# Four feed-forward blocks with three pairs of tiles each by seven block products

### Which function is being tuned?

```python
def swiglu(h, w_in, w_out):
    gate, up = jnp.split(h @ w_in, 2, axis=-1)
    return (jax.nn.silu(gate) * up) @ w_out
...
        x = x + 0.5 * swiglu(rms_norm(x, ffn_norm[l, 0]), ffn_w_in[l, 0], ffn_w_out[l, 0])
...
        x = x + 0.5 * swiglu(rms_norm(x, ffn_norm[l, 1]), ffn_w_in[l, 1], ffn_w_out[l, 1])
        if l == N_A_LAYERS - 1:
            k_sh, v_sh = shared_kv(x, kv_norm, w_kv, k_norm)
```

### Which lines change?

A pair of tiles (512 gate and 512 up columns) can be taken as a product of two 2 x 2 block matrices: the halves of the tokens by the halves of the contraction, and the halves of the contraction by gate and up. Of the 11 tiles of each block, the pairs (2, 3), (5, 6) and (8, 9) are formed by seven block products of 12 matmuls (`wide_products`) in place of eight; tiles 0, 1, 4, 7 and 10 stay as they were. Sums of weight blocks are formed by an accumulating DMA on the GpSimd queue (`t1`, `t3`) and on VectorE (`t2`, `t4`); sums of token blocks are formed once per block (`token_sums`, `token_rest`); partial results are combined on VectorE (`partial`). The blocks have raw buffers of their own (`wide_raw`), the third feed-forward block another set. The loops over tiles become straight code. The second half of the keys is turned at the end of the key and value stage, and scaled by VectorE in the third feed-forward block (`keys_out_dve`).

```diff
+WIDE_FFNS = (0, 1, 2, 3)
...
+FFN_UNITS = {f: [("R", i) for i in range(FTILES)] if f not in WIDE_FFNS else
+             [("R", 0), ("R", 1), ("S", 2), ("R", 4), ("S", 5), ("R", 7), ("S", 8), ("R", 10)] for f in range(4)}
...
+        def wide_buffers(b11, t3, b21, b22, t1):
+
+            return {"b11": b11, "t2": b11, "t4": b11, "t3": t3, "b21": b21, "b22": b22, "t1": t1}
+        wide_raw = {f: wide_buffers(bigs(0), bigs(1), bigs(2), bigs(3), hf_flat) for f in (0, 1, 3)}
+        wide_raw[2] = wide_buffers(bigs(2), bigs(3), bigs(4), hf_flat, aux[:, 0:SLOTW])
+        WIDE_HOME = {"t1": 0, "b11": 1, "t3": 2, "b22": 3, "b21": 4}
+        WIDE_SOURCE = {"t1": (0, 1), "b11": (0, 0), "t3": (0, 1), "b22": (1, 1), "b21": (1, 0)}
+        WIDE_ADDED = {"t1": (0, 0), "t3": (1, 1)}
+        WIDE_SUMS = {"t2": 1, "t4": 2}
...
+        def wide_pool(pool, f, tiles):
+
+            for tile in tiles:
+                for step in ("t1", "t3"):
+                    wide_landed(pool, step, f, tile)
+                    pool.dma_start(wide_raw[f][step].rearrange("p (k c) -> p k c", k=4),
+                                   wide_block(f, tile, *WIDE_ADDED[step]), accum_op=ALU.add)                        .then_inc(S(f"{step}_added"), 16)
+
+        def wide_summed(eng, step, f, tile):
+            eng.wait_ge(S("wide_sum"), EARLIER["wide_sum"] + 2 * wide_number(f, tile) + WIDE_SUMS[step])
...
+                def ring(kind, i):
+                    n = SLOT[f, kind, i]
+                    last = max(m for m in range(n % WRING, n, WRING) if slot_loads(m))
+                    sp.wait_ge(S("w_lo"), last + 1)
+                    if kind == "o":
...
+                def wide(block, i):
+                    if i == 2:
+                        sp.wait_ge(S("slot_done"), base + (f in (0, 2)))
+                    else:
+                        sp.wait_ge(S("w_lo"), SLOT[f, "t4" if block == "b11" else block, i - 3] + 1)
+                        if block == "t1":
+                            wide_summed(sp, "t2", f, i - 3)
+                    sp.dma_start(wide_raw[f][block].rearrange("p (k c) -> p k c", k=4), wide_block(f, i, *WIDE_SOURCE[block]))                      .then_inc(S(f"wide_loaded{WIDE_HOME[block]}"), 16)
+                ring("g0", 1)
+                ring("g1", 1)
+                ring("o", 0)
+                wide("t1", 2)
+                wide("b11", 2)
+                wide("b22", 2)
+                wide("t3", 2)
+                wide("b21", 2)
+                for i in (2, 5, 8):
+                    ring("o", i - 1)
+                    ring("g0", i + 2)
+                    ring("g1", i + 2)
+                    if i < 8:
+                        wide("t1", i + 3)
+                        wide("t3", i + 3)
+                    ring("o", i)
+                    if i < 8:
+                        ring("o", i + 1)
+                        wide("b11", i + 3)
+                        wide("b22", i + 3)
+                        wide("b21", i + 3)
+                ring("o", FTILES - 2)
+                ring("o", FTILES - 1)
...
         def split_hi(act, n, i, loaded):
-            act.wait_ge(S(f"w_loaded{i}"), loaded)
+            if isinstance(n, int) and n in FFN_SLOT and not slot_loads(n):
+                f, step, tile = FFN_SLOT[n]
+                if step in WIDE_SUMS:
+                    wide_summed(act, step, f, tile)
+                elif step in WIDE_ADDED:
+                    wide_added(act, step, f, tile)
+                else:
+                    wide_landed(act, step, f, tile)
+            else:
+                act.wait_ge(S(f"w_loaded{i}"), loaded)
...
+            def block(tile, step, b, a_hi, a_lo, start, stop):
+
+                n = SLOT[f, step, tile]
+                pe.wait_ge(S("w_lo"), n + 1)
+                wh, wl = (w[n % WRING][:, :].rearrange("p (k c) -> p k c", k=4) for w in (w_hi, w_lo))
+                for k in range(4):
+                    for m, (a, w) in enumerate(((a_hi, wh), (a_hi, wl), (a_lo, wh))):
+                        mm = pe.matmul(bank[b][:, :], a[:, k, :], w[:, k, :], start=(start and k == 0 and m == 0),
+                                       stop=(stop and k == 3 and m == 2), skip_group_check=True)
+                mm.then_inc(S("slot_done"), 1)
+
+            def of_tokens(tt, half):
+                return [a[:, 4 * half:4 * half + 4, tt * P:(tt + 1) * P] for a in (hh, hl)]
+
+            def of_sums(i):
+                return [t.rearrange("p (s k t) -> p s k t", s=4, k=4)[:, i, :, :] for t in token_parts[f]]
+
+            def wide_products(tile):
+
+                w = wide_number(f, tile)
+
+                def summed(count):
+                    pe.wait_ge(S("ffn_sum"), EARLIER["ffn_sum"] + 5 * w + count)
+                block(tile, "b11", 0, *of_tokens(0, 0), True, False)
+                pe.wait_ge(S("token_sum"), EARLIER["token_sum"] + WIDE_FFNS.index(f) + 1)
+                block(tile, "t1", 3, *of_sums(0), True, False)
+                block(tile, "t2", 1, *of_sums(1), True, False)
+                n = SLOT[f, "o", tile - 1]
+                down_wait(n, tile - 1)
+                for part in range(4):
+                    mm = down(n, n % WRING, False, False, part)
+                mm.then_inc(S("slot_done"), 1)
+                summed(1)
+                block(tile, "t3", 1, *of_sums(2), False, False)
+                pe.wait_ge(S("gate_copy"), EARLIER["gate_copy"] + w + 1)
+                block(tile, "b21", 0, *of_tokens(0, 1), False, True)
+                summed(2)
+                block(tile, "t4", 1, *of_tokens(1, 1), False, True)
+                summed(3)
+                block(tile, "b22", 3, *of_sums(3), False, True)
+
+            def wide_turn(tile):
+
+                pe.wait_ge(S("ffn_mult"), FTILES * f + tile + 2)
+                for q in range(2):
+                    for a in range(2):
+                        for tt in range(TT):
+                            mm = pe.transpose(bank[1 + 2 * q][:, a * T + tt * P:a * T + (tt + 1) * P],
+                                              wide_up[tt][:, (2 * q + a) * P:(2 * q + a + 1) * P], ident[:, :])
+                    mm.then_inc(S("ffn_turned"), 1)
+
+            def wide_down(tile):
+
+                n = SLOT[f, "o", tile]
+                down_wait(n, tile)
+                for part in range(4):
+                    mm = down(n, n % WRING, False, False, part, tile)
+                mm.then_inc(S("slot_done"), 1)
+
+            def ordinary_products(tile):
+
+                n = SLOT[f, "g0", tile]
+                gate_up(n, 0, n % WRING, (0, 2))
+                wide_turn(tile - 2)
+                gate_up(n + 1, 1, (n + 1) % WRING, (0, 2))
+                wide_down(tile - 2)
+                wide_down(tile - 1)
+                turn_act(tile, 2)
...
+            if f in WIDE_FFNS:
+                for tile in (2, 5, 8):
+                    wide_products(tile)
+                    if tile < 8:
+                        ordinary_products(tile + 2)
+                n = SLOT[f, "g0", FTILES - 1]
+                gate_up(n, 0, n % WRING, (0, 2))
+                wide_turn(8)
+                gate_up(n + 1, 1, (n + 1) % WRING, (0, 2))
+                wide_down(8)
+                n += 1
+                down_wait(n + 2, FTILES - 2)
+                if f == 3:
+                    turn_residual(0)
+                    turn_residual(1)
...
+            def gate_copy(tile):
+
+                act.wait_ge(S("slot_done"), SLOT[f, "b11", tile] + 1)
+                act.activation(wide_silu[1], bank[0][:, :], ACT.Copy).then_inc(S("gate_copy"), 1)
+
+            def wide_silu_out(tile, tt):
+
+                if tt == 0:
+                    act.wait_ge(S("slot_done"), SLOT[f, "b21", tile] + 1)
+                    act.activation(wide_silu[0], bank[0][:, :], ACT.Silu, scale=rms_column[:, 0:1]).then_inc(S("ffn_silu"), 1)
+                else:
+                    act.wait_ge(S("ffn_sum"), EARLIER["ffn_sum"] + 5 * wide_number(f, tile) + 4)
+                    act.activation(wide_silu[1], wide_silu[1], ACT.Silu, scale=rms_column[:, 1:2]).then_inc(S("ffn_silu"), 1)
+
+            def wide_round(tile):
+
+                for q in range(2):
+                    act.wait_ge(S("ffn_turned"), FTILES * f + tile + q + 1)
+                    act.activation(wide_act[f][0][q], bank[1 + 2 * q][:, :], ACT.Copy)\
+                       .then_inc(S("ffn_act_hi"), 1)
...
+            if f in WIDE_FFNS:
+                for k in range(KT):
+                    a = act.activation(fm(token_flat)[:, k, :], xf[:, k, :], ACT.Copy, scale=col(GAIN[norm], k))
+                a.then_inc(S("token_sum_hi"), 1)
...
+            if f in WIDE_FFNS:
+                act.wait_ge(S("token_sum_hi"), EARLIER["token_sum_hi"] + 3 * WIDE_FFNS.index(f) + 2)
+                act.activation(token_parts[f][0], token_sum_flat, ACT.Copy).then_inc(S("token_sum_hi"), 1)
...
+            if f in WIDE_FFNS:
+                for tile in (2, 5, 8):
```

(231 more changed lines are left out.)

65 lines of the change are left out of this document (42 added, 23 removed).

### What does the profiler show before the change?

How to read it: one execution, slowest core, us unless ns; L and a number is a source line. 1 busy time by engine, 2 the same in 40 slices (tenths; PEclk the granted TensorE clock), 3 DMA queues, 4 the chain that set the end, 5 groups by cost and what they waited for, 6 DMA issues and landing times.

```text
span 2090.6 us, 30419 instructions
## 1 busy us (share of the span) xinstructions
PE 1896.9 (91%) x11687; PEld 1386.2 (66%) x11687; DVE 1322.3 (63%) x2197; ACT 809.0 (39%) x1285; POOL 605.2 (29%) x650
## 2 busy tenths in 40 slices
PE   7999888898777777789999998999999999989999
PEld 4997854443222222238888888888887888778887
DVE  4877796776677667556546675465547554676454
ACT  3336333222212211115445473354345434575443
POOL 1000267777777777742000004240000000020000
PEclk9999999999999999999999999999999999999999
DMA  9983599999999999997553330056555555415553
GB/s 354 355 292 95 181 349 407 409 409 409 409 409 409 409 409 406 409 349 226 181 188 134 101 101 4 11 178 198 181 181 181 173 189 182 159 62 182 183 195 104
DMA packets 251470, 510.35 MB, mean 244 GB/s; under 512 B 14810, under 2 KB 165036, under 8 KB 248284
## 3 DMA queue, kind: packets, MB, share of 16 engines
q1 hardware_dynamic: 173802, 233.95, 34.0%
q0 software_dynamic: 74416, 270.83, 32.8%
q10 hardware_dynamic: 3138, 4.00, 0.6%
HBM read 507.68 MB, written 1.05 MB: 243 GB/s over the span
## 4 chain that ended last, share of the span: by engine, by line
PE 61%; DMA 15%; POOL 9%; DVE 7%; issue 5%; ACT 3%; SPq 0%; DVEq 0%; ACTq 0%; POOLq 0%
PE bank_pair L760 23%; PE bank_pair L794 11%; PE bank_pair L443 10%; DMA hf<-in_peer_v,aux 6%; POOL big L1978 6%; DMA big<-in_peer_v,aux 4%; PE bank_pair L1850 4%; PE bank_pair L3225 2%; POOL aux L1978 2%; PE bank_pair L2720 2%; POOL hf L1978 1%; DMA big<-in_w_mod 1%; DMA hf<-in_peer_u,aux 1%; DMA big<-in_peer_u,aux 1%; PE bank_pair L809 1%
## 5 line engine op out<-in xcount | busy, mean ns | idle before, releaser
L354 DVE TENSOR_TENSOR w_lo<-w_raw,w_hi 128x2048 fp32r<-128x2048 f32 x196 | 449.1, 2292 | 257.7 <-ACT w_hi L349 257.4
L349 ACT ACTIVATE w_hi<-w_raw 128x2048 fp32r<-128x2048 f32 x196 | 374.5, 1912 | 222.4 <-PE bank_pair L760 110.9
L1850 PE MATMUL bank_pair<-big 128*128 128x512 f32 x676 | 335.7, 620 | 93.6 <-DMA big<-in_peer_v,aux 85.1
L1850 PEld LDWEIGHTS bank_pair<-big 128*128 128x128 f32 x676 | 115.9, 190 | 291.1 <-DMA big<-in_peer_v,aux 196.2
L2096 DVE SCALAR_TENSOR_TENSOR big<-big,bank_pair 128x1024 f32<-128x1024 f32 x172 | 209.8, 1220 | 128.6 <-DMA big<-in_peer_u,aux 127.9
L760 PE MATMUL bank_pair<-w_hi,hh 128*128 128x512 f32 x704 | 278.5, 397 | 3.1 <-DVE x L1654 1.7
L760 PE MATMUL bank_pair<-w_lo,hh 128*128 128x512 f32 x704 | 274.0, 391 | 0.0
L760 PE MATMUL bank_pair<-w_hi,hl 128*128 128x512 f32 x704 | 265.6, 390 | 0.2 <-DVE hl L695 0.2
L1978 POOL DMA_INDIRECT big<-in_peer_v,aux x172 | 167.1, 972 | 65.9 <-issue 31.5
L1978 POOL DMA_INDIRECT big<-in_peer_u,aux x172 | 163.1, 948 | 74.4 <-issue 46.9
L443 PE MATMUL bank_pair<-hh,w_hi 128*128 128x256 f32 x560 | 160.6, 287 | 0.6 <-DVE w_lo L354 0.5
(11 more groups left out here) (516 smaller groups left out, 3261.3 us busy)
## 6 DMA issues: line engine op xcount, KB each, us to landing
w_raw<-in_ffn_w_in SPq DMA_DIRECT2D x176, 512.0 KB, 4.7
w_raw<-in_ffn_w_out SPq DMA_DIRECT2D x44, 1024.0 KB, 4.9
big<-in_w_mod SPq DMA_DIRECT2D x24, 1024.0 KB, 8.1
w_raw<-in_w_in SPq DMA_DIRECT2D x22, 1024.0 KB, 9.5
w_raw<-in_rwkv_w_rkv SPq DMA_DIRECT2D x12, 1024.0 KB, 5.1
w_raw<-in_peer_w_query SPq DMA_DIRECT2D x8, 1024.0 KB, 6.2
w_raw<-in_w_kv SPq DMA_DIRECT2D x8, 1024.0 KB, 5.0
w_raw<-in_w_out SPq DMA_DIRECT2D x4, 1024.0 KB, 5.1
```

Of the source, the lines that this page charges most:

```text
L349: act.activation(to, w_raw[i][:, :], ACT.Copy).then_inc(S("w_hi"), 1)
L354: dve.tensor_tensor(lo, w_raw[i][:, :], hi.bitcast(F32), ALU.subtract).then_inc(S("w_lo"), 1)
L1850: mm = pe.matmul(bank[4 + 2 * tt + half][:, :], diag[:, r % VDIAGS, :], ring_rows[turn % RROWS][:, half * 512:(half + 1) * 512], start=(r ...
```

### How long did it take before?

| | before |
|---|---|
| time, median of 3 runs (lowest to highest) | 2090.34 us (2088.83 to 2093.92) |
| profiled execution: its own time, its span | 2092.65 us, 2090.6 us |
| granted TensorE clock, mean | 0.989 |
| busy, share of the span: TensorE matmul / VectorE / ScalarE / GpSimd | 91% / 63% / 39% / 29% |
| HBM read over the span | 243 GB/s |
| chain of work that ended last: TensorE / DMA / GpSimd / VectorE | 61% / 15% / 9% / 7% |
| of it `gate_up` (L760), `down` (L794) | 23%, 11% |

### What was predicted before the run?

TensorE was taken to set the pace in the feed-forward blocks: 2090.3 us, less 32.7 us for dropped matmuls, plus 7 us for stalls and block edges, gave 2065 us, with a range of 2055 to 2083 us.

### Did it help?

The kernel needs nearly the same time, 0.39% more.

| | before | after |
|---|---|---|
| median (lowest to highest), 28 runs each | 2092.98 us (2088.76 to 2103.76) | 2101.53 us (2096.66 to 2112.62) |
| ratio to before, 95% interval | 1 | 1.0039 (1.0026 to 1.0053) |
| profiled execution, its span | 2090.6 us | 2107.2 us |
| the four blocks, first to last 512-column matmul | 187.0 + 186.5 + 187.6 + 187.5 = 748.6 us | 195.9 + 188.1 + 186.4 + 184.8 = 755.2 us |

The kernel became slower by 0.4%. The spans differ by 16.6 us and the medians by 8.5 us: in the profiled executions the first block starts at 943.0 us before and at 950.9 us after, and the granted clock between 200 and 350 us, in work that the change does not touch, was 0.95 and 0.89. The four blocks, which carry the change, took 6.6 us more.

What follows compares the result with a forecast made beforehand.

Steps and rivals of the forecast that it cites:

- TensorE sets the pace, and 12 matmuls fewer per pair are worth 2.7 us, 32.7 us in all: Feed-forward blocks: 12 matmuls of 0.227 us leave the chain per pair, three pairs in each of four blocks, 32.7 us.
- VectorE has room: 41 of 47.7 us: Pair plus ordinary tile: VectorE's added work fits, about 41 us where TensorE needs 47.7 us.
- 0.3 us of stall per pair, and 3 us for the edges of the blocks; 7 us in all: Stalls in pairs 4 us; token sums at block starts, key scaling and residual turns 3 us; 7 us added.
- What a stop costs is its length: Not stated in the prediction: its 7 us allowance for stalls and edges has no term for a lower clock.
- The loads land in about 5 us: Feed-forward loads: landing in about 5 us, issued a whole pair ahead in the steady state.
- The way to the other side: Two accumulating transfers in a row hold TensorE 3 us or more in each of 12 pairs: 2095 us; slower: 0.06.

Runs made afterwards that it cites:

- the three edits: Against the changed kernel: last slot's split before the last wait, token copies before the mean square, RWKV loads behind the first pair's accumulating transfers; 2078.22 us, ratio 0.9923.

### Why was the prediction wrong?

The forecast was 2065 us, a gain of 25 us on the 2090.3 us that it started from; the measured difference was a loss of 8.5 us. The main cause is that at the edges of the four blocks TensorE was stopped by single operations standing late in the fixed order of ScalarE, VectorE and the GpSimd queue, and ran on at a lower clock behind the stops: 24.3 us of stops and an estimated 12.4 us of lower clock against a gain of 31 us. Moving three of these operations, with the seven products and all the added work kept, took the kernel from 2101.5 us, slower than the kernel before (2093.0 us beside it), to 2078.2 us, faster than it (2095.7 us beside it).

- *TensorE sets the pace, and 12 matmuls fewer per pair are worth 2.7 us, 32.7 us in all.* Right: a pair with an ordinary tile went from 50.4 to 47.8 us, 31 us over twelve pairs.
- *VectorE has room: 41 of 47.7 us.* Right for the steady run of pairs: 38.8 of 47.8 us, and no stop there. At the start of the second block it was full: with the three operations moved, VectorE had no gap for 14 us ahead of a stop of 1.3 us.
- *0.3 us of stall per pair, and 3 us for the edges of the blocks; 7 us in all.* This is the step that failed. The slots were followed for the steady run; for the first and last ones of a block the sum has only the 3 us, and they lost 37 us, stops and lower clock together. At the end of the first three blocks ScalarE made the high part of the last weight tile only after it had waited for the last transposes, which holds TensorE for 2.75 us. Moving that one call took the kernel to 2087.4 us, below the 2095.7 us of the kernel before. At the start of the first, second and fourth block eight token copies (3.3 us) stood between the mean square and the first gate and held the transposes for 2.8 us; with them alone moved into idle time ahead, the kernel took 2094.3 us. The third block, which waits for no mean square, had no such stop in the changed kernel either.
- *What a stop costs is its length.* This was assumed without being said. In the profiled execution seven stops of 2.7 to 5.6 us were each followed by 5.8 to 7.5 us at a mean granted clock of 0.58 to 0.81, which by the estimate above cost another 12.4 us; the steady stretch was at 1.00. How much a stop costs beyond its length is not fixed, though: in other executions stops of 2.8 us were followed by 7.5 us at 1.00.
- *The loads land in about 5 us.* Too short: the block loads landed after a median of 14.6 us and the `w_out` loads after 10.0 us, with 545 MB read in place of 508 MB; no run shows how much of that is the added reading. In the steady run they are issued early enough, and TensorE waited for none.
- *The way to the other side: slow accumulating transfers hold every pair by 3 us.* Half right. They are slow, a median of 15.6 us for 1 MB into `big`, but they held TensorE only in the first pair of two blocks: 5.6 us in the first block, where one took 22.5 us behind seven loads for the next stage in the same queue, and 1.5 us in the third, where the chain of waits goes back to one of 12.1 us. With the seven loads behind it, the transfer in the first block took 14.2 us and the kernel 2094.75 us.

Not settled is how the last 11 us of the gain (20 us of 31 us in the blocks with the three edits) would come back. The stops that remain are 8.2 us: two of 1.5 us, in the first and third block, go back to an accumulating transfer of 12.0 us in the block's first pair, one of 1.3 us in the second block to a full VectorE, one of 2.8 us in the first block to a late weight block of its second pair, and two are of 0.5 to 0.6 us. The stop in the first block moves from pair to pair with the loads of the next stage.

### What carries over to other kernels?

When an inner loop is made shorter, follow the first and the last iteration slot by slot on every engine, too: in a program whose engines run fixed orders, a few calls placed behind waits at the edges can cost as much as the loop gains (36.7 us here, stops and lower clock together, against 31 us). Price a TensorE stop by its length and allow for a stretch at the lower clock behind it, which came after 13 of 19 stops of 2.7 to 2.9 us here. Where a block starts, look at what else stands in the same DMA queue: behind seven loads an accumulating transfer of 1 MB took 22.5 us, ahead of them 14.2 us, and while TensorE waited for no transfer in the steady run, it stood for 5.6 us behind the slow one.

### What did the hardware show?

- The lower clock does not follow every stop of one length. The blocks of the changed kernel and of the kernels with an edit hold 19 stops of 2.7 to 2.9 us; 13 were followed by 7.5 us at a mean granted clock of 0.59 to 0.81 and 6 by 7.5 us at 1.00. The stop of 2.8 us before the second block's first transposes was followed by 7.5 us at a granted clock of 0.81 in the changed kernel, and by 7.5 us at 1.00 with the last slot's split moved, which does not touch it. In the kernel with the three edits a stop of 2.8 us was followed by the row below, and a stop of 1.5 us by 8.8 us at 1.00.

```profile
1026.10:1033.60 7.50, 7.46 (x35) 1.00 0.51 173
```

- An accumulating transfer of 1 MB from DRAM into SBUF took a median of 11.0 us into `hf` (nine transfers) and of 15.6 us into `big` (twelve); the plain 1 MB loads into `hf` took 7.7 us (twelve).
